# One 128-byte buffer that nothing reads is removed from a one-core transformer block on Trainium2

## The chip, the core and the metric

The kernel runs on one core of one Trainium2 chip. Its metric is the device time of one execution, in microseconds, given as the median of several runs. A profiled execution has a time of its own and a span, which runs from the first to the last profiled instruction of the core.

## What is computed

Two layers of a block over 256 tokens of width 1024, all in float32. Each layer mixes the tokens (twelve heads of dilated attention and eight heads of chunked retention out of one projection of 7424 columns, gated and projected back) and then applies a feed-forward network of width 2816: a dense one in the first layer, eight experts with two chosen per token in the second. Cut to what matters here:

```python
for layer in range(DEPTH):                                  # DEPTH = 2
    sh1, sc1, g1, sh2, sc2, g2 = split(silu(c) @ w_ada[layer] + b_ada[layer], 6)
    h = rms_norm(x, norm_pre_mix[layer]) * (1.0 + sc1) + sh1
    x = x + g1 * rms_norm(token_mixer(h, ...), norm_post_mix[layer])
    h = rms_norm(x, norm_pre_ffn[layer]) * (1.0 + sc2) + sh2
    y = swiglu(h, ...) if layer % 2 == 0 else moe_swiglu(h, ...)   # 8 experts, top 2
    x = x + g2 * rms_norm(y, norm_post_ffn[layer])
def swiglu(h, w_gate, w_up, w_down):
    return (silu(h @ w_gate) * (h @ w_up)) @ w_down
```

## The kernel before

Every weight matrix is cut into slabs of 128 partitions by 2048 float32 (1 MB, 8192 bytes in each partition). SyncE streams the slabs from HBM in an order written out by hand (`static_slabs`, `ffn_order`, `dense_order`) into eleven slots, four in the buffer `raw_a` and seven in `raw_b`; it waits only for a slot to be free. ScalarE rounds a slab to `w_hi` (L553), VectorE subtracts to get the rest `w_lo` (L1326), and both are kept in three slots in the 32-bit format float32r. The activations are split the same way, into pairs `xt_hi`/`xt_lo` (normalised tokens, transposed), `aT_hi`/`aT_lo` (the hidden activations of the feed-forward network, transposed), `xg_hi`/`xg_lo` (the tokens gathered for one expert) and, in `att_parts`, the two parts of the attention output.

TensorE multiplies in `product` (L827 to L829): for each 512 columns of a slab three matmuls, high by high, high by low, low by high. The activation tile of 128 columns (512 bytes per partition) is the stationary operand, which a weight load puts into the array ahead of the matmul; the slab's 512 columns (2048 bytes per partition) are the moving one. Only the first groups of the input projection (L1071 to L1074) turn this round: 128 columns of the slab are stationary and 256 columns of `xt` move. Where two tiles of tokens are worked at once, `product` goes through them in turn. The dense network reads `xt` and `aT` (and `xg` as extra room for two late groups); seven experts ran with one tile, from `xg` and `aT`, and one with two tiles, from `xt` and `aT`. Between groups TensorE also does transposes in plain float32 (L938) and puts an expert's result back (L1251).

The buffers are laid out by `sb`, one after another in the order in which they are declared, each start rounded up to 32 bytes, so a buffer's place depends on the sizes of all those declared ahead of it. `h_nat`, `y_sum`, the buffer of the change and all behind it lie over the buffers of the token mixer, which are no longer used by then; the waits between the two uses are on semaphores, not on places. The starts, in bytes of each partition, with the rest by 512 in brackets:

- `w_hi` 16512 (128), `w_lo` 41088 (128), `raw_a` 65664 (128), `xt_hi` 118912 (128), `xt_lo` 127104 (128), `att_parts` 137952 (224)
- `apart` 158720 (0), `aT_hi` 158848 (128), `aT_lo` 160896 (128), `xg_hi` 162944 (128), `xg_lo` 167040 (128), ten small buffers of the expert choice from 171136, `raw_b` 171904 (384)

A slab's slot is 8192 bytes, a moving operand starts at a multiple of 2048 bytes within it and a stationary tile at a multiple of 512 bytes within its buffer, so each tile's rest by 512 is that of its buffer.

Of the kernel before, what the change touches and what calls it, by code (L numbers as in the profile page):

```python
# [26 lines left out]
P = 128  # L27
# [219 lines left out]
def hybrid_block_kernel(nc, x, c_cols, b_ada, stream, experts, gain_cols, post_mix, post_ffn, w_router, b_router,  # L247
                        mix_table, perm_table, out):
    with ExitStack() as ctx:
        def sb(name, shape, dt=F32, where=ctx):  # L250
            return where.enter_context(nc.sbuf_tensor(name, shape, dt))
# [64 lines left out]
        y_sum = sb("y_sum", [P, TILES, D])  # L316
        att_hi, att_lo = (att_parts[:, i, :, :] for i in range(2))
        act_s, act_m = h_tmp[:, 0, :, :], h_tmp[:, 1, :, :]
        sb("apart", [P, 32])
        aT_hi = sb("aT_hi", [P, TILES, 256], F32R)  # L320
        aT_lo = sb("aT_lo", [P, TILES, 256], F32R)
        xg_hi = sb("xg_hi", [P, KD, P], F32R)
# [1501 lines left out]
```

## Time and profile before

| | |
|---|---|
| median of 3 runs | 1724.92 us (1722.26 to 1725.75) |
| the profiled execution | 1722.26 us |
| its span | 1720.5 us, 20850 instructions |
| outside the span | 1.8 us |
| TensorE (PE) busy | 1642.6 us, 95% of the span |
| VectorE (DVE), ScalarE (ACT), GpSimd (POOL) busy | 1310.1, 945.0, 93.1 us |
| mean granted TensorE clock | 0.983 of full speed |
| read from HBM | 448 MB, 261 GB/s over the span |

PE stands for matmuls, PEld for weight loads, which overlap them. Matmuls are pipelined: the recorded duration of one reaches back into the one before, so the pace of a stretch is read from the distance between starts, not from the durations.

### The profile page before, as it was taken

Reading aid. Unit: us, or ns where it says so; the run is one execution under the profiler, and the core shown is the slowest. Engines: PE = TensorE matmul, PEld = TensorE weight load, DVE = VectorE, ACT = ScalarE, POOL = GpSimd, SP = SyncE. Lnnn points to the kernel's source line nnn. Section 1 sums busy time; section 2 is a strip of 40 time slices with the busy share of each in tenths; the row PEclk is TensorE's granted clock in tenths of the full one; section 3 lists DMA queues with packets and bytes.
Section 4 is the critical chain, followed back from the end, with each engine's and each line's share of the span. In section 5 each row is a group of like instructions: output and inputs, shape, how many; then the busy total and the mean of one; then the engine's idle time right before and its main releaser. Section 6 shows DMA issues by size and latency. Waiting matters only on the chain.

```text
span 1720.5 us, 20850 instructions
## 1 busy us (share of the span) xinstructions
PE 1642.6 (95%) x7944; PEld 1351.0 (79%) x7945; DVE 1310.1 (76%) x1234; ACT 945.0 (55%) x924; POOL 93.1 (5%) x102
## 2 busy tenths in 40 slices
PE   3999999999989999997999999999999999999996
PEld 3877887788878878876887888888788888878884
DVE  7998586888668655767888989888898988855545
ACT  2344554433343445544777767677776767734342
POOL 1006020000000040100000000000000000000000
PEclk9999999999999999996999999999999999999998
DMA  8996434988338634355998989899898989945500
GB/s 329 364 345 217 143 116 188 362 311 319 119 120 336 240 135 141 130 210 211 347 369 314 372 311 368 330 349 373 309 374 310 361 338 348 374 173 183 184 25 26
DMA packets 64744, 450.38 MB, mean 262 GB/s; under 512 B 9106, under 2 KB 9106, under 8 KB 10516
## 3 DMA queue, kind: packets, MB, share of 16 engines
q1 hardware_dynamic: 63956, 449.27, 69.0%
q8 instruction: 45, 0.74, 0.2%
q14 instruction: 39, 0.32, 0.1%
q0 software_dynamic: 704, 0.05, 0.0%
HBM read 448.24 MB, written 1.05 MB: 261 GB/s over the span
## 4 chain that ended last, share of the span: by engine, by line
PE 91%; DVE 6%; ACT 1%; issue 1%; DMA 1%; SPq 0%; POOL 0%; DVEq 0%; ACTq 0%; POOLq 0%
PE ps L827 25%; PE ps L829 25%; PE ps L828 25%; PE ps L1244 2%; PE ps L1251 2%; PE ps L938 2%; DVE w_lo L1326 1%; PE ps L1071 1%; PE ps L1073 1%; PE ps L1074 1%; PE ps L1106 1%; PE ps L870 1%; DMA X<-in_x_dram 1%; PE ps L1097 1%; DVE nat L1341 1%
## 5 line engine op out<-in xcount | busy, mean ns | idle before, releaser
L1326 DVE TENSOR_TENSOR w_lo<-raw_a,w_hi 128x2048 fp32r<-128x2048 f32 x190 | 436.5, 2303 | 157.1 <-ACT w_hi L553 153.9
L1326 DVE TENSOR_TENSOR w_lo<-raw_b,w_hi 128x2048 fp32r<-128x2048 f32 x185 | 423.3, 2291 | 84.0 <-ACT w_hi L553 81.7
L553 ACT ACTIVATE w_hi<-raw_a 128x2048 fp32r<-128x2048 f32 x190 | 362.2, 1911 | 137.0 <-DMA raw_a<-in_stream_dram 69.4
L553 ACT ACTIVATE w_hi<-raw_b 128x2048 fp32r<-128x2048 f32 x185 | 353.9, 1913 | 61.6 <-PE ps L829 61.6
L827 PE MATMUL ps<-w_hi,xt_hi 128*128 128x512 f32 (+1 forms) x864 | 342.6, 397 | 6.1 <-DVE xt_lo L1364 6.1
L829 PE MATMUL ps<-w_hi,xt_lo 128*128 128x512 f32 (+1 forms) x864 | 335.1, 388 | 0.0
L828 PE MATMUL ps<-w_lo,xt_hi 128*128 128x512 f32 (+1 forms) x864 | 334.6, 387 | 0.0
L827 PE MATMUL ps<-w_hi,xg_hi 128*128 128x512 f32 x632 | 258.6, 409 | 1.5 <-DVE xg_lo L1733 1.5
L829 PE MATMUL ps<-w_hi,xg_lo 128*128 128x512 f32 x632 | 247.4, 392 | 0.0
L828 PE MATMUL ps<-w_lo,xg_hi 128*128 128x512 f32 x632 | 246.2, 390 | 0.0
L827 PEld LDWEIGHTS ps<-w_hi,xt_hi 128*128 128x128 f32 x864 | 163.5, 189 | 40.4 <-DVE xt_lo L1364 7.4
L829 PEld LDWEIGHTS ps<-w_hi,xt_lo 128*128 128x128 f32 x864 | 163.3, 189 | 33.7
L828 PEld LDWEIGHTS ps<-w_lo,xt_hi 128*128 128x128 f32 x864 | 163.5, 189 | 31.8 <-issue 1.0
L827 PE MATMUL ps<-w_hi,aT_hi 128*128 128x512 f32 x468 | 183.6, 392 | 1.2 <-ACT acc L799 1.2
L829 PE MATMUL ps<-w_hi,aT_lo 128*128 128x512 f32 x468 | 182.2, 389 | 0.0
L828 PE MATMUL ps<-w_lo,aT_hi 128*128 128x512 f32 x468 | 182.2, 389 | 0.0
L827 PEld LDWEIGHTS ps<-w_hi,xg_hi 128*128 128x128 f32 x632 | 118.6, 188 | 27.2 <-issue 4.5
L828 PEld LDWEIGHTS ps<-w_lo,xg_hi 128*128 128x128 f32 x632 | 119.0, 188 | 26.2 <-issue 3.3
L829 PEld LDWEIGHTS ps<-w_hi,xg_lo 128*128 128x128 f32 x632 | 118.6, 188 | 26.3
L646 ACT ACTIVATE aT_hi<-ps 128x256 fp32r<-128x256 f32 (+1 forms) x97 | 41.6, 429 | 160.9 <-PE ps L938 160.9
L640 ACT ACTIVATE h_tmp<-ps 128x256 f32<-128x256 f32 (+1 forms) x99 | 43.0, 434 | 122.8 <-PE ps L829 122.8
L827 PEld LDWEIGHTS ps<-w_hi,aT_hi 128*128 128x128 f32 x468 | 87.9, 188 | 19.0 <-issue 1.2
(233 smaller groups left out, 1722.0 us busy)
## 6 DMA issues: line engine op xcount, KB each, us to landing
raw_b<-in_experts_dram SPq DMA_DIRECT2D x168, 1024.0 KB, 4.8
raw_a<-in_stream_dram SPq DMA_DIRECT2D x128, 1024.0 KB, 5.5
raw_a<-in_experts_dram SPq DMA_DIRECT2D x98, 1024.0 KB, 4.8
raw_b<-in_stream_dram SPq DMA_DIRECT2D x29, 1024.0 KB, 5.1
table<-in_mix_table_dram SPq DMA_DIRECT2D x2, 576.0 KB, 5.5
X<-in_x_dram SPq DMA_DIRECT2D x1, 1024.0 KB, 10.6
G<-in_post_mix_dram SPq DMA_DIRECT2D x2, 512.0 KB, 5.8
G<-in_post_ffn_dram SPq DMA_DIRECT2D x2, 512.0 KB, 6.8
```

The lines of the kernel that those rows point to most:

```text
L553: act.activation(w_hi[:, at % SPLIT_SLOTS, :], raw(j), ACT.Copy).then_inc(hi_done, 1)
L640: act.activation(act_s[:, 0:tiles, :], v, ACT.Silu).then_inc(s_ready, 1)
L646: act.activation(hi[:, 0:tiles, :], v, ACT.Copy).then_inc(aT_hi_ready, 1)
L827: pe.matmul(o, xh, whi, start=first, stop=False)
L828: pe.matmul(o, xh, wlo, start=False, stop=False)
L829: ins = pe.matmul(o, xl, whi, start=False, stop=last)
L870: ins = pe.transpose(ps(turn_bank(step))[:, i * P:(i + 1) * P], src, ident)
L938: ins = pe.transpose(ps(2 * (q % 2) + t)[:, i * P:(i + 1) * P], act_m[:, t, i * P:(i + 1) * P], ident)
L1071: pe.matmul(o, wh, xt_hi[:, k, :], start=(k == 0 and b % 2 == 0), stop=False, skip_group_check=True)
L1244: ins = pe.matmul(ps(2 + i)[:, kk * P:(kk + 1) * P], h_nat[:, t, k * P:(k + 1) * P], pick[:, t, :], start=(t == 0), stop=(t == 1))
L1251: pe.matmul(ps(6 + i % 2), pickT[:, t * P:(t + 1) * P], y_one[:, half * 512:(half + 1) * 512], start=True, stop=True).then_inc(back_psum, 1)
L1326: dve.tensor_tensor(w_lo[:, a, :], raw(j), w_hi[:, a, :].bitcast(F32), ALU.subtract).then_inc(lo_done, 1)
```

## The change

One declaration is taken out. No instruction reads or writes the buffer `apart`; no instruction, wait, queue or size is changed. What changes is the place of everything declared behind it: `aT_hi`, `aT_lo`, `xg_hi`, `xg_lo`, the ten small buffers and `raw_b` start 128 bytes lower, at 158720 (0), 160768 (0), 162816 (0), 166912 (0), 171008 on, and 171776 (256). All that is declared ahead of it stays.

```diff
         y_sum = sb("y_sum", [P, TILES, D])
         att_hi, att_lo = (att_parts[:, i, :, :] for i in range(2))
         act_s, act_m = h_tmp[:, 0, :, :], h_tmp[:, 1, :, :]
-        sb("apart", [P, 32])
         aT_hi = sb("aT_hi", [P, TILES, 256], F32R)
         aT_lo = sb("aT_lo", [P, TILES, 256], F32R)
         xg_hi = sb("xg_hi", [P, KD, P], F32R)
```

## Rows read from the trace of the kernel before

**Rows 1.** The page: span, and busy time (us, share, instructions) by engine.
```profile
span 1720.5 us, 20850 instructions
PE 1642.6 (95%) x7944; PEld 1351.0 (79%) x7945; DVE 1310.1 (76%) x1234; ACT 945.0 (55%) x924; POOL 93.1 (5%) x102
```

**Rows 2.** The page: the chain that ended last, by engine and by line.
```profile
PE 91%; DVE 6%; ACT 1%; issue 1%; DMA 1%; SPq 0%; POOL 0%; DVEq 0%; ACTq 0%; POOLq 0%
PE ps L827 25%; PE ps L829 25%; PE ps L828 25%; PE ps L1244 2%; PE ps L1251 2%; PE ps L938 2%; DVE w_lo L1326 1%; PE ps L1071 1%; PE ps L1073 1%; PE ps L1074 1%; PE ps L1106 1%; PE ps L870 1%; DMA X<-in_x_dram 1%; PE ps L1097 1%; DVE nat L1341 1%
```

**Rows 3.** Groups by line: the products of moved tiles (count | busy us, mean ns).
```profile
L827 PE MATMUL ps<-w_hi,xg_hi 128*128 128x512 f32 x632 | 258.6, 409 | 1.5 <-DVE xg_lo L1733 1.5
...
L828 PE MATMUL ps<-w_lo,xg_hi 128*128 128x512 f32 x632 | 246.2, 390 | 0.0
L827 PE MATMUL ps<-w_hi,aT_hi 128*128 128x512 f32 x468 | 183.6, 392 | 1.2 <-ACT acc L799 1.2
...
L828 PE MATMUL ps<-w_lo,aT_hi 128*128 128x512 f32 x468 | 182.2, 389 | 0.0
```

**Rows 4.** Stretch 830 to 1290 us: PE, PEld, DVE, ACT, POOL busy, clock, DMA.
```profile
830.00:1290.00 460.00, 460.00 (x2119) 375.40 (x2119) 400.75 (x299) 330.61 (x271) 0.00 (x0) 1.00 0.91 348
```

**Rows 5.** Timeline of PE in one run of an expert (start, duration in us).
```profile
831.79 0.48 PE L827 MATMUL ps<-w_hi,xg_hi 128*128 128x512 f32 x1
832.10 0.40 PE L828 MATMUL ps<-w_lo,xg_hi 128*128 128x512 f32 x1
...
834.19 0.39 PE L828 MATMUL ps<-w_lo,xg_hi 128*128 128x512 f32 x1
...
834.64 0.39 PE L827 MATMUL ps<-w_hi,aT_hi 128*128 128x512 f32 x1
...
839.86 0.39 PE L829 MATMUL ps<-w_hi,xg_lo 128*128 128x512 f32 x1
```

**Rows 6.** Timeline of PE: the attention product, 24 matmuls with tiles from `att_parts`.
```profile
243.43 0.40 PE L828 MATMUL ps<-w_lo,att_parts 128*128 128x512 f32 x1
...
248.35 0.40 PE L828 MATMUL ps<-w_lo,att_parts 128*128 128x512 f32 x1
```

**Rows 7.** Timeline of PE: the retention product that follows, tiles from `xt`.
```profile
253.69 0.48 PE L827 MATMUL ps<-w_hi,xt_hi 128*128 128x512 f32 x1
...
255.37 0.39 PE L828 MATMUL ps<-w_lo,xt_hi 128*128 128x512 f32 x1
...
259.45 0.39 PE L828 MATMUL ps<-w_lo,xt_hi 128*128 128x512 f32 x1
```

**Rows 8.** Timeline of PE: the turned products, slab stationary and 256 columns moving.
```profile
58.17 0.28 PE L1074 MATMUL ps<-xt_hi,w_lo 128*128 128x256 f32 x1
...
63.93 0.28 PE L1074 MATMUL ps<-xt_hi,w_lo 128*128 128x256 f32 x1
```

**Rows 9.** Lines 1326 and 553: duration ns min/median/max, first and last start us.
```profile
L1326 DVE TENSOR_TENSOR w_lo<-raw_a,w_hi x190: 2280/2293/2709, 23.4 to 1696.8; 128x2048 fp32r<-128x2048 f32 x190
L1326 DVE TENSOR_TENSOR w_lo<-raw_b,w_hi x185: 2282/2293/2296, 330.3 to 1681.9; 128x2048 fp32r<-128x2048 f32 x185
...
L553 ACT ACTIVATE w_hi<-raw_a x190: 1892/1911/1923, 20.6 to 1694.8; 128x2048 fp32r<-128x2048 f32 x190
L553 ACT ACTIVATE w_hi<-raw_b x185: 1904/1911/1924, 326.7 to 1679.9; 128x2048 fp32r<-128x2048 f32 x185
```

**Rows 10.** Tile `raw_b`: what its instructions' engines waited for (us, times).
```profile
  ACT w_hi L553: 81.7, 131
  PE ps L829: 61.6, 53
```

**Rows 11.** Waits of SyncE's DMA queue: who waited for whom (us, times, longest).
```profile
SPq L405 <- DVE w_lo L1326: 1253.2, 353, 28.9
```

## The prediction

> **What bounds the kernel now.** I read the page first, from its busy times to the chain of waits, then the groups by line, then the timeline of PE alone. The page shows PE busy for 1642.6 of 1720.5 us [rows 1], and the chain of waits lies on PE for 91% of the span, 75% of it in the three matmuls of `product` [rows 2]. In the middle of the expert stage there is no gap at all: 460.00 us busy in 460.00 us, at a granted clock of 1.00, which is the 2.4 GHz level, while VectorE has 59 us to spare and ScalarE 129 [rows 4]. So the time is the number of matmuls times the distance between their starts, and only what alters that distance can alter the time. The reader should take the distance from the timeline, because a recorded duration of 389 ns [rows 3] holds part of the matmul before.
>
> In the expert run of [rows 5], 36 matmuls long, the first start to the second is 310 ns, then come nine distances in 832.10 to 834.19, 232.2 ns each, and then twenty-five in 834.19 to 839.86, 226.8 ns each. The run goes from `xg` tiles to `aT` tiles and back inside the second part, with the same pace. The `xt` tiles settle at the same pace: eighteen distances in 255.37 to 259.45, 226.7 ns [rows 7]. 512 columns at 2.4 GHz are 213.3 ns, so each settled matmul takes 13.3 ns more than its columns. The turned products show the same surplus with half the columns: forty-eight distances in 58.17 to 63.93 are 120.0 ns, against 106.7 ns of columns [rows 8]. The surplus goes with each matmul and its weight load and not with the columns, so it is where a stationary tile's place could come in.
>
> **Does a tile's place come in?** One product says that it can. The attention product has the same code and order of tiles as the retention product, and its slab lies in the same three slots, but its stationary tiles lie in `att_parts`. Twenty-one distances in 243.43 to 248.35 take 4.92 us, 234.3 ns each, and the pace does not settle to the end of the run [rows 6], where `xt` has settled within eight matmuls [rows 7]. Their durations of 0.40 us against 0.39 us say the same. What differs is the place: `att_parts` starts at 137952, every other float32r tile and every slab at a rest of 128 by 512.
>
> The Trainium skill, page "SBUF — State Buffer", section "Who interferes with whom", gives TensorE two independent read ports, one for the moving operand and one for the weight load, and says "PE and ACT never wait on anyone"; by that rule the sum below is 0 and neither of the two rivals that need an effect of place has any chance. The trace does not agree with the rule as it stands: 234.3 against 226.7 ns with the same code [rows 6, 7].
>
> **The change part by part.** It removes no instruction, wait or transfer, and adds none. It moves six things by 128 bytes.
>
> The stationary tiles `aT` and `xg` come first. 3 x 632 and 3 x 468 matmuls read them, 3300 of 7944 [rows 1, 3] (each of the three lines of `product` has the same count), all on the chain. Their rest by 512 goes from 128 to 0, a place that no float32r tile of the trace has, so the price is bounded from both sides. The upper end is the only other place that has rows: 234.3 - 226.7 = 7.6 ns more for a settled matmul. In a run like that of [rows 5] that is 25 x 7.6 + 9 x (234.3 - 232.2) = 209 ns, and 3300/36 = 92 such runs make 19.2 us. The lower end is the surplus, which is all that a weight load can give back: 3300 x 13.3 ns = 44 us less.
>
> I take 0. Two readings fit the row of `att_parts`. Either the start must be a multiple of 64 or 128 bytes (137952 is a multiple of 32 but not of 64, so its 512 bytes spread over one more piece of that size), or the tile must have the same rest by 512 as the slab that moves past it. The new starts are multiples of 128, indeed of 512, so the first reading puts them beside the tiles that run at 226.7 ns, and the row nearest to them is [rows 7]. I prefer the first reading for two reasons. The loss has the size of one more piece: 64 bytes are sixteen columns, 6.7 ns at 2.4 GHz, against 7.6 ns. And where rows have a choice of offsets between two buffers, they show no difference: VectorE reads `raw_a` at the rest of `w_hi` and `raw_b` 256 bytes off it, both in 2293 ns, and ScalarE takes 1911 ns for both [rows 9]. These are other engines, so the second reading stays open.
>
> Next `raw_b`. Its readers' medians do not depend on the offset [rows 9]; should they cost 10 ns more or less each, VectorE's spare 59 us in 460 [rows 4] covers 185 x 10 ns = 1.9 us. Its loads land at a start that is now a multiple of 256. Faster loads give nothing: no instruction on `raw_b` waits for a transfer, only for ScalarE and PE [rows 10], and the queue spends 1253 us waiting for VectorE to free slots [rows 11]. Slower ones would first eat that wait. Price 0, with no end of the range.
>
> The ten small buffers, and the writes of `aT` and `xg` by ScalarE and VectorE, cost 0: the same instructions of the same size, with nothing else queued behind them. The moved buffers sit over mixer buffers whose last reader is ordered by semaphores, so no wait gets later: 0.
>
> **The sum.** 1722.26 (1720.5 of span and 1.8 around it) + 0 = 1722.3 us. The profiled execution is the lowest of the three runs, 2.7 us under their median; a median is what will be compared, so I carry the 0 to it: 1724.9 us. The runs spread over 3.5 us, 0.2% of the time, and that is about what can be told from no change.
>
> **The rivals.** Slower, because the distance to the slab decides. Its place is the weight load of `aT` and `xg` tiles, read while the slab streams past; it decides if a rest of 0 against the slab's 128 never settles, as 224 against 128 does not. For it: [rows 6] is the only row with a tile off the slab's rest, and it is slow for the whole run. Against it: that tile is also the only one that is not a multiple of 64. Price +19.2 us: 1741.5 on the profiled execution, 1744 us by the median. A mild form, in which only the settling gets longer, lies between.
>
> Faster, because the equal rests are what costs the 13.3 ns. If tile and slab at the same rest meet in the same part of the memory, moving the tiles away frees some of the surplus. For it: every settled row has equal rests and the same 13.3 ns [rows 5, 7, 8]. Against it: the one unequal row is slower, not faster [rows 6]. No row tells how much; the middle of 0 and 44 gives -22 us, 1703 us.
>
> Nothing is moved in effect. If places matter only by pieces up to 128 bytes, the removal does nothing; this is the forecast itself. Loads of `raw_b` that run faster end there too.
>
> **How the numbers follow.** No change 0.53, slower by the distance 0.34, faster by it 0.13. Within 0.2% comes from the first case, less a little for a mild form of the second: faster 0.13, same 0.51, slower 0.36. The likeliest case alone spans 1721 to 1728 us. To leave out no more than 2 in 10 the range must take in the slower case with its price of 19 us and a few us of spread: 1720 to 1748. The faster case and the far tail stay outside.
>
> **What would show it.** In the profile after, the timeline of an expert run should again settle at 226.7 ns after about ten matmuls, with 389 ns as the median duration for `aT` and `xg`, and with 234.3 ns still for `att_parts`. If the slower rival is right, the groups of `aT` and `xg` show 395 to 400 ns, `xt` in the dense network stays at 387 to 390, and the expert stage grows by about 2 us per expert. If the faster one is right, the same groups fall below 389 ns and the chain shifts from PE towards VectorE. Any change in which the pace of these 3300 matmuls is as before and the time is not would prove the prediction wrong in another place: the slabs of `raw_b`, seen as waits for a transfer.

## The result

| | us |
|---|---|
| before, median of 6 runs | 1726.06 (1722.26 to 1727.25) |
| after, median of 6 runs | 1741.03 (1739.74 to 1746.39) |
| ratio after / before | 1.0086, 95% interval 1.0073 to 1.0100 |
| profiled execution after, its span | 1740.05, 1738.2 |

The kernel became slower by 15.0 us (1741.03 - 1726.06). The forecast of no change was wrong. The slower rival, the distance to the slab, is what happened, at 15 us instead of its 19.2.

The lines of the changed kernel are one lower than before: `product` is L826 to L828, the split is L552 and L1325. First the page: span, busy times, the chain by engine and by line, as in [rows 1, 2].

```profile
span 1738.2 us, 20850 instructions
PE 1660.9 (96%) x7944; PEld 1357.8 (78%) x7945; DVE 1310.2 (75%) x1234; ACT 943.8 (54%) x924; POOL 93.0 (5%) x102
...
PE 91%; DVE 6%; ACT 1%; issue 1%; DMA 1%; SPq 0%; POOL 0%; DVEq 0%; ACTq 0%; POOLq 0%
PE ps L826 26%; PE ps L828 25%; PE ps L827 25%; PE ps L1243 2%; PE ps L1250 2%; PE ps L937 2%; DVE w_lo L1325 1%; PE ps L1070 1%; PE ps L1072 1%; PE ps L1073 1%; PE ps L869 1%; PE ps L1105 1%; DMA X<-in_x_dram 1%; PE ps L1096 1%; DVE nat L1340 1%
```

The same number of matmuls keeps PE busy for 18.3 us longer (1660.9 - 1642.6), VectorE, ScalarE and GpSimd work as long as before to within 1.2 us, and the chain still lies on PE for 91%. So no other engine became the bound and no new wait came in; the matmuls themselves take more time. The groups by line (count | busy us, mean ns) say which ones, against [rows 3]:

```profile
L826 PE MATMUL ps<-w_hi,xt_hi 128*128 128x512 f32 (+1 forms) x864 | 344.9, 399 | 5.9 <-DVE xt_lo L1363 5.8
...
L827 PE MATMUL ps<-w_lo,xt_hi 128*128 128x512 f32 (+1 forms) x864 | 336.2, 389 | 0.0
L826 PE MATMUL ps<-w_hi,xg_hi 128*128 128x512 f32 x632 | 260.7, 412 | 1.7 <-DVE xg_lo L1732 1.7
...
L827 PE MATMUL ps<-w_lo,xg_hi 128*128 128x512 f32 x632 | 249.1, 394 | 0.0
L826 PE MATMUL ps<-w_hi,aT_hi 128*128 128x512 f32 x468 | 186.6, 399 | 1.2 <-ACT acc L798 1.2
L827 PE MATMUL ps<-w_lo,aT_hi 128*128 128x512 f32 x468 | 185.0, 395 | 0.0
```

On the low slab, where the mean holds no start of a run, `xg` went from 390 to 394 ns and `aT` from 389 to 395; `xt`, which didn't move, went from 387 to 389, most of it because 12 of its 864 matmuls there, in place of 7, ran wholly or in part at 1.2 GHz and took over 450 ns (more on the clock under "Still open"). A mean duration reaches back into the matmul before, so the pace itself comes from the timeline of PE (start, duration). The first stretch is an expert's run of 36, of the same pattern as in [rows 5]; the second a dense run of 72, 24 with `xt`, 24 with `aT` and 24 with `xt` again. In both one slab follows another with no gap.

```profile
845.61 0.39 PE L827 MATMUL ps<-w_lo,xg_hi 128*128 128x512 f32 x1
...
847.70 0.39 PE L827 MATMUL ps<-w_lo,xg_hi 128*128 128x512 f32 x1
...
853.51 0.39 PE L828 MATMUL ps<-w_hi,xg_lo 128*128 128x512 f32 x1
...
331.58 0.39 PE L826 MATMUL ps<-w_hi,xt_hi 128*128 128x512 f32 x1
...
334.07 0.40 PE L828 MATMUL ps<-w_hi,xt_lo 128*128 128x512 f32 x1
...
337.09 0.39 PE L826 MATMUL ps<-w_hi,aT_hi 128*128 128x512 f32 x1
...
339.65 0.40 PE L828 MATMUL ps<-w_hi,aT_lo 128*128 128x512 f32 x1
...
342.62 0.39 PE L826 MATMUL ps<-w_hi,xt_hi 128*128 128x512 f32 x1
...
345.12 0.39 PE L828 MATMUL ps<-w_hi,xt_lo 128*128 128x512 f32 x1
```

In the expert run the nine distances from 845.61 to 847.70 are 232.2 ns, exactly as before; but the twenty-five that follow, to 853.51, are 232.4 ns, where [rows 5] had 226.8. The run no longer settles. The dense run shows the cause's reach within one run: eleven distances with `xt` are 226.4 ns (334.07 - 331.58 = 2.49 us), eleven with `aT` 232.7 (2.56), and eleven with `xt` again 227.3 (2.50). The engine, the slabs and the clock are the same; only the stationary tile has changed.

Below, "settled pace" is the mean distance between starts from the thirteenth matmul of a run on, over the whole trace. The trace holds starts to 1 ns, finer than the lines shown. Before it is 226.67 ns for `aT`, `xg` and `xt` and 234.55 for `att_parts`; after it is 232.8 for `aT`, 233.0 for `xg`, 226.7 for `xt` in runs of its own and 227.2 where a run mixes it with `aT`, and 234.55 for `att_parts`. With the unsettled starts of the runs included, `aT` goes from 227.04 to 232.64 ns over 1378 distances and `xg` from 228.63 to 232.45 over 1732: 7.7 + 6.6 = 14.3 us, against the 15.0 between the medians.

In the stretch of [rows 4] the engine is as full as before:

```profile
830.00:1290.00 460.00, 460.00 (x2089) 370.95 (x2088) 394.23 (x294) 324.67 (x267) 0.00 (x0) 1.00 0.90 341
```

460.00 us busy of 460 at the same granted clock of 1.00, but 2089 matmuls instead of 2119. A view of busy shares alone would show nothing here. The queue that fetches the slabs only waits longer for VectorE than in [rows 11]:

```profile
SPq L404 <- DVE w_lo L1325: 1269.7, 353, 28.8
```

Could another engine or a DMA, reading or writing beside the moved tiles, be what slows TensorE? One place answers it. At 490 us the same twelve matmuls with `xg` tiles, well inside a run, go by while nothing else on the core works (columns as in [rows 4]; first before, then after):

```profile
490.42:492.91 2.49, 2.49 (x12) 2.06 (x11) 0.00 (x0) 0.00 (x0) 0.00 (x0) 1.00 0.00 0
492.13:494.70 2.57, 2.57 (x12) 2.07 (x11) 0.00 (x0) 0.00 (x0) 0.00 (x0) 1.00 0.00 0
```

The windows run from the first start to the last: eleven distances of 226.4 ns before and 233.6 after, with VectorE, ScalarE, GpSimd and the DMA engines at 0.00. The loss is there without them, so it lies within TensorE's own work.

### The profile page after: what moved, and what is told of

Same layout as the page of the kernel before. It is cut to its first block, busy times and chain, and to the rows that moved or that the text cites. A ratio compares the mean times of both kernels' runs of the same rounds, so it can differ in the third digit from the quotient of the medians.

```text
span 1738.2 us, 20850 instructions
## 1 busy us (share of the span) xinstructions
PE 1660.9 (96%) x7944; PEld 1357.8 (78%) x7945; DVE 1310.2 (75%) x1234; ACT 943.8 (54%) x924; POOL 93.0 (5%) x102
## 4 chain that ended last, share of the span: by engine, by line
PE 91%; DVE 6%; ACT 1%; issue 1%; DMA 1%; SPq 0%; POOL 0%; DVEq 0%; ACTq 0%; POOLq 0%
PE ps L826 26%; PE ps L828 25%; PE ps L827 25%; PE ps L1243 2%; PE ps L1250 2%; PE ps L937 2%; DVE w_lo L1325 1%; PE ps L1070 1%; PE ps L1072 1%; PE ps L1073 1%; PE ps L869 1%; PE ps L1105 1%; DMA X<-in_x_dram 1%; PE ps L1096 1%; DVE nat L1340 1%
## 5 line engine op out<-in xcount | busy, mean ns | idle before, releaser
L1325 DVE TENSOR_TENSOR w_lo<-raw_a,w_hi 128x2048 fp32r<-128x2048 f32 x190 | 436.6, 2303 | 165.3 <-ACT w_hi L552 163.8
L1325 DVE TENSOR_TENSOR w_lo<-raw_b,w_hi 128x2048 fp32r<-128x2048 f32 x185 | 423.3, 2292 | 91.5 <-ACT w_hi L552 90.9
L552 ACT ACTIVATE w_hi<-raw_a 128x2048 fp32r<-128x2048 f32 x190 | 362.1, 1910 | 146.1 <-DMA raw_a<-in_stream_dram 73.2
L552 ACT ACTIVATE w_hi<-raw_b 128x2048 fp32r<-128x2048 f32 x185 | 353.8, 1913 | 66.1 <-PE ps L828 66.1
L826 PE MATMUL ps<-w_hi,xt_hi 128*128 128x512 f32 (+1 forms) x864 | 344.9, 399 | 5.9 <-DVE xt_lo L1363 5.8
L828 PE MATMUL ps<-w_hi,xt_lo 128*128 128x512 f32 (+1 forms) x864 | 336.7, 390 | 0.0
L826 PE MATMUL ps<-w_hi,xg_hi 128*128 128x512 f32 x632 | 260.7, 412 | 1.7 <-DVE xg_lo L1732 1.7
L828 PE MATMUL ps<-w_hi,xg_lo 128*128 128x512 f32 x632 | 250.2, 396 | 0.0
L826 PEld LDWEIGHTS ps<-w_hi,xt_hi 128*128 128x128 f32 x864 | 164.7, 191 | 39.9 <-DVE xt_lo L1363 6.8
L828 PEld LDWEIGHTS ps<-w_hi,xt_lo 128*128 128x128 f32 x864 | 164.1, 190 | 34.0
L826 PE MATMUL ps<-w_hi,aT_hi 128*128 128x512 f32 x468 | 186.6, 399 | 1.2 <-ACT acc L798 1.2
L828 PE MATMUL ps<-w_hi,aT_lo 128*128 128x512 f32 x468 | 184.5, 394 | 0.0
L826 PEld LDWEIGHTS ps<-w_hi,xg_hi 128*128 128x128 f32 x632 | 119.5, 189 | 29.3 <-issue 3.8
L828 PEld LDWEIGHTS ps<-w_hi,xg_lo 128*128 128x128 f32 x632 | 119.0, 188 | 27.6
L826 PEld LDWEIGHTS ps<-w_hi,aT_hi 128*128 128x128 f32 x468 | 88.3, 189 | 21.0 <-issue 1.2
```

Of the source, the lines that this page charges most:

```text
L552: act.activation(w_hi[:, at % SPLIT_SLOTS, :], raw(j), ACT.Copy).then_inc(hi_done, 1)
L826: pe.matmul(o, xh, whi, start=first, stop=False)
L828: ins = pe.matmul(o, xl, whi, start=False, stop=last)
L1325: dve.tensor_tensor(w_lo[:, a, :], raw(j), w_hi[:, a, :].bitcast(F32), ALU.subtract).then_inc(lo_done, 1)
```

## The experiments

Each was timed in turns with the kernel before. The tiles' place is given as the distance of their rest from the slabs' rest.

**Place or distance?** After the change the tiles lie at a rest of 0, where no tile was before, and 128 bytes below the slabs. Two kernels separate these two. The first takes the changed kernel and moves the slabs and `xt`, and what is declared between them, to 0 as well:

```diff
+        gains = sb("gains", [P, LAYERS * 2, KD])
+        shift = sb("shift", [P, LAYERS * 2, KD])
+        scale = sb("scale", [P, LAYERS * 2, KD])
         w_hi = sb("w_hi", [P, SPLIT_SLOTS, SLAB], F32R)
...
-        gains = sb("gains", [P, LAYERS * 2, KD])
-        shift = sb("shift", [P, LAYERS * 2, KD])
-        scale = sb("scale", [P, LAYERS * 2, KD])
         ssum = sb("ssum", [P, TILES])
```

> The small buffers gains, shift and scale (384 bytes) are declared ahead of w_hi in the changed kernel, so that the slabs, xt, aT and xg all start at a rest of 0 by 512. Distance theory (a stationary tile settles at 226.7 ns only if its rest by 512 is that of the slab that moves past it): everything settles at 226.7 ns again, time as before, 1726 us. Absolute theory (a tile must start at an odd multiple of 128 bytes): aT and xg stay near 233 ns and the xt products, some 2340 matmuls, join them at about 5 ns more each, 1741 + 12 = 1753 us.

Measured: 1724.96 us, ratio to before 0.9988 (0.9971 to 1.0005). The timeline of an expert's run of 36, and of the attention product:

```profile
847.71 0.39 PE L827 MATMUL ps<-w_lo,xg_hi 128*128 128x512 f32 x1
...
853.37 0.39 PE L828 MATMUL ps<-w_hi,xg_lo 128*128 128x512 f32 x1
...
242.65 0.39 PE L827 MATMUL ps<-w_lo,att_parts 128*128 128x512 f32 x1
...
247.54 0.40 PE L827 MATMUL ps<-w_lo,att_parts 128*128 128x512 f32 x1
```

Twenty-five distances in 5.66 us, 226.4 ns: the tiles are at 0 as in the changed kernel, and the loss is gone. `att_parts` stays where it was but the slabs moved, and its twenty-one distances go from 234.3 ns [rows 6] to 232.9 (4.89 us). The second kernel makes the same move of slabs and `xt` in the kernel before, so that `aT` and `xg` keep their old rest of 128 and lose its equality:

```diff
+        gains = sb("gains", [P, LAYERS * 2, KD])
+        shift = sb("shift", [P, LAYERS * 2, KD])
+        scale = sb("scale", [P, LAYERS * 2, KD])
         w_hi = sb("w_hi", [P, SPLIT_SLOTS, SLAB], F32R)
...
         sb("apart", [P, 32])
         aT_hi = sb("aT_hi", [P, TILES, 256], F32R)
```

> The same three buffers ahead of w_hi in the kernel before: slabs and xt at a rest of 0, aT and xg keep their places at 128. Distance theory: xt settles at 226.7 ns, aT and xg do not and take about 233 ns, 1741 us as in the changed kernel. Absolute theory: aT and xg settle, xt does not, about 12 us over the kernel before, 1738 us. The timeline tells them apart, the time does not.

Measured: 1740.56 us, ratio 1.0089 (1.0063 to 1.0114), the loss of the change without the change. The same expert run:

```profile
847.40 0.39 PE L828 MATMUL ps<-w_lo,xg_hi 128*128 128x512 f32 x1
...
853.21 0.40 PE L829 MATMUL ps<-w_hi,xg_lo 128*128 128x512 f32 x1
```

5.81 us for twenty-five, 232.4 ns. A rest of 128 that was fast is now slow, and a rest of 0 that was slow is fast: the place alone decides nothing, the distance does.

**Which of the moved things?** The next moves `raw_b` as the change does (with five small buffers ahead of it) but not `aT` and `xg`, and the one after it `aT` alone.

```diff
-        one_hot = sb("one_hot", [P, TILES, 2, EXPERTS])
...
+        one_hot = sb("one_hot", [P, TILES, 2, EXPERTS])
```

(taken from ahead of `raw_b` to behind it)

> One part of the change alone: in the kernel before, one_hot (128 bytes) is declared behind raw_b, so raw_b starts 128 bytes lower, at 171776, and aT and xg stay. Both theories of the stationary tile: no change, 1726 us within 0.2%. If the slabs' slots carry part of the 15 us (the readers or the loads of raw_b): up to 1730 us, with longer instructions of VectorE or ScalarE on raw_b or waits for its transfers.

Measured: 1726.27 us, ratio 0.9999 (0.9984 to 1.0015), settled pace of `aT` and `xg` 226.67 ns. `raw_b` has no part in it.

```diff
-        sb("apart", [P, 32])
         aT_hi = sb("aT_hi", [P, TILES, 256], F32R)
         aT_lo = sb("aT_lo", [P, TILES, 256], F32R)
+        sb("apart", [P, 32])
         xg_hi = sb("xg_hi", [P, KD, P], F32R)
```

> The other part split: apart is declared between aT_lo and xg_hi, so only aT moves to a rest of 0, and xg and raw_b stay. Both theories of the stationary tile: aT at about 233 ns, xg at 226.7 ns once it has settled, and about half of the loss, 1404 matmuls by 5.6 ns = 8 us, plus some ns for each return to xg: 1734 to 1736 us. If the loss came from another moved buffer: 1726 us.

Measured: 1736.76 us, ratio 1.0068 (1.0042 to 1.0093). The groups by line:

```profile
L828 PE MATMUL ps<-w_lo,xg_hi 128*128 128x512 f32 x632 | 246.2, 390 | 0.0
...
L828 PE MATMUL ps<-w_lo,aT_hi 128*128 128x512 f32 x468 | 184.8, 395 | 0.0
```

`aT` alone has the changed kernel's 395 ns, `xg` the 390 of before. That is 11 of the 15 us with 1404 of the 3300 matmuls, more than their share of the count: the `xg` tiles that follow a stretch of `aT` need several matmuls to settle anew, so their mean over the whole trace is 229.9 ns against 228.6 before.

**Which distances?** Two kernels first: the tiles 128 bytes above the slab instead of below it, and 64 below.

```diff
-        sb("apart", [P, 32])
+        logits = sb("logits", [P, TILES, EXPERTS])
+        best = sb("best", [P, TILES, 8])
+        best_i = sb("best_i", [P, TILES, 8], U32)
+        best_f = sb("best_f", [P, TILES, 8])
         aT_hi = sb("aT_hi", [P, TILES, 256], F32R)
```

> The changed kernel with four of the small buffers (logits, best, best_i, best_f) declared ahead of aT_hi: the aT and xg tiles start at a rest of 256 by 512, 128 bytes above the slabs' 128, where the changed kernel has them 128 below. If only an equal rest gives the short distance, aT and xg again settle near 232.8 ns, xt stays at 226.7, and the time is 1740 us (ratio 1.008). If what matters is the rest by 256 of the sum or the side on which the tile lies, so that +128 is another case than -128, aT and xg settle elsewhere: at 226.7 ns the time would be 1725 us. If the multiples of 64 bytes decided, 1725 us too.

Measured: 1739.11 us, ratio 1.0081 (1.0064 to 1.0097); settled 232.8 ns for `aT`, 233.0 for `xg`. 128 above costs what 128 below costs.

```diff
-        sb("apart", [P, 32])
+        sb("apart", [P, 16])
```

> The kernel before with the unused buffer at 64 bytes instead of 128: aT and xg at a rest of 64, 64 bytes below the slabs' 128. If any unequal rest costs the same, 232.8 ns settled and 1740 us (ratio 1.008). If the cost grows with the distance, about half of it: 229.7 ns and 1732 us. If places less than 128 bytes apart count as equal, 226.7 ns and 1725 us.

Measured: 1727.02 us, ratio 1.0010 (0.9995 to 1.0026). An expert's run:

```profile
845.61 0.39 PE L828 MATMUL ps<-w_lo,xg_hi 128*128 128x512 f32 x1
...
851.33 0.39 PE L829 MATMUL ps<-w_hi,xg_lo 128*128 128x512 f32 x1
```

5.72 us, 228.8 ns, between the two paces; settled it is 228.9. By the means over the whole trace (`aT` 228.93 ns, `xg` 229.08) that is 1.9 x 1378 + 0.45 x 1732 = 3.4 us, and the time can't be told from before. It looked like a cost that grows with the distance, and the next three kernels tested this.

```diff
-        sb("apart", [P, 32])
+        sb("apart", [P, 48])
```

> The kernel before with the unused buffer at 192 bytes: aT and xg at a rest of 192, 64 bytes above the slabs' 128, between the equal place (226.7 ns) and that of att_parts (96 above, 234.3 ns). If any unequal rest costs, between 232 and 235 ns settled and 1739 to 1744 us (ratio 1.008 to 1.011). If the cost grows with the distance, about 231 ns and 1735 us. If places less than 128 bytes apart on one side count as equal, 1725 us.

Measured: 1742.20 us, ratio 1.0097 (1.0080 to 1.0114); settled 233.3 ns. An expert's run:

```profile
845.78 0.40 PE L828 MATMUL ps<-w_lo,xg_hi 128*128 128x512 f32 x1
...
851.61 0.39 PE L829 MATMUL ps<-w_hi,xg_lo 128*128 128x512 f32 x1
```

5.83 us for twenty-five, 233.2 ns, at a start that is a multiple of 64.

```diff
-        sb("apart", [P, 32])
+        sb("apart", [P, 24])
```

> The kernel before with the unused buffer at 96 bytes: aT and xg at a rest of 96, 32 bytes below the slabs' 128, halfway between the equal place (226.7 ns) and 64 below (228.9 ns on the mean, measured). If the cost below the slab grows with the distance, about 227.8 ns, and a time of 1725 to 1729 us. If only multiples of 64 are good places, 233 ns or more and 1740 us.

Measured: 1740.57 us, ratio 1.0101 (1.0078 to 1.0123).

```profile
846.88 0.40 PE L828 MATMUL ps<-w_lo,xg_hi 128*128 128x512 f32 x1
...
852.71 0.40 PE L829 MATMUL ps<-w_hi,xg_lo 128*128 128x512 f32 x1
```

5.83 us, 233.2 ns: 32 bytes off the equal place cost more than 64, so a cost that grows with the distance is out.

```diff
-        sb("apart", [P, 32])
+        sb("apart", [P, 8])
```

> The kernel before with the unused buffer at 32 bytes: aT and xg at a rest of 32, 96 bytes below the slabs' 128, halfway between 64 below (228.9 ns) and 128 below (232.8 ns). If the cost below the slab grows with the distance, about 231 ns and 1732 to 1736 us. If only multiples of 64 are good places, 233 ns or more and 1740 us.

Measured: 1743.17 us, ratio 1.0111 (1.0088 to 1.0134); settled 233.3 ns for `aT`, 233.2 for `xg`.

**By 512 or by 256?** The prediction counted rests by 512, as the tiles are 512 bytes long. This kernel puts the tiles 256 bytes from the slab (slabs and `xt` moved to 0 as in the first experiment, and):

```diff
+        logits = sb("logits", [P, TILES, EXPERTS])
+        best = sb("best", [P, TILES, 8])
+        best_i = sb("best_i", [P, TILES, 8], U32)
+        best_f = sb("best_f", [P, TILES, 8])
         aT_hi = sb("aT_hi", [P, TILES, 256], F32R)
```

> The changed kernel with gains, shift and scale declared ahead of w_hi (slabs and xt at a rest of 0 by 512) and the four small buffers declared ahead of aT_hi (aT and xg at a rest of 256): the tiles lie 256 bytes from the slabs' rest. If the rest by 256 is what has to be equal, aT and xg settle at 226.7 ns and the time is 1725 us. If the rest by 512 is, they settle near 233 ns and the time is 1740 us (ratio 1.008).

Measured: 1724.33 us, ratio 1.0000 (0.9985 to 1.0015). An expert's run:

```profile
843.53 0.39 PE L827 MATMUL ps<-w_lo,xg_hi 128*128 128x512 f32 x1
...
849.20 0.39 PE L828 MATMUL ps<-w_hi,xg_lo 128*128 128x512 f32 x1
```

5.67 us, 226.8 ns, as at equal rests; settled 226.67. What has to be equal is the rest by 256. All settled paces in `product`, by the tile's rest less the slab's, by 256:

| distance | 0 | 32 | 64 | 96 | 128 | 160 (-96) | 192 (-64) | 224 (-32) |
|---|---|---|---|---|---|---|---|---|
| settled pace, ns | 226.7 | not run | 233.3 | 234.6 | 232.8 | 233.3 | 228.9 | 233.3 |

96 is `att_parts` in the kernel before; 224 was taken twice, with `aT` and `xg` at 32 below (233.3) and with `att_parts` and the slabs at 0 (233.4 in the first experiment), and two different tiles give the same number.

**Was that what slowed the attention product?** The prediction's only evidence was `att_parts`. Here it starts at the slabs' rest, and nothing else moves that `product` reads:

```diff
-        ssum = sb("ssum", [P, TILES])
-        var = sb("var", [P, TILES])
-        std = sb("std", [P, TILES])
...
         att_parts = sb("att_parts", [P, 2, 2, T], F32R)
+        ssum = sb("ssum", [P, TILES])
+        var = sb("var", [P, TILES])
+        std = sb("std", [P, TILES])
```

> The kernel before with three small buffers declared behind att_parts, which so starts at a rest of 128 by 512, equal to the slabs', instead of 224. If the distance to the slab is what made its matmuls slow, the attention product settles at 226.7 ns instead of 234.3, within some ten matmuls, and the product gets 0.1 to 0.2 us shorter in each place: a time of 1724 to 1726 us that can't be told from before (ratio 0.999 to 1.001). If something else of that product (its code or its neighbours) made it slow, it stays at 234 ns.

Measured: 1724.96 us, ratio 0.9992 (0.9982 to 1.0001). The attention product in the timeline:

```profile
243.64 0.48 PE L827 MATMUL ps<-w_hi,att_parts 128*128 128x512 f32 x1
...
246.25 0.39 PE L829 MATMUL ps<-w_hi,att_parts 128*128 128x512 f32 x1
...
248.97 0.39 PE L829 MATMUL ps<-w_hi,att_parts 128*128 128x512 f32 x1
```

Twelve distances from 246.25 to 248.97 are 226.7 ns, where [rows 6] never settled. Its 48 matmuls (two layers) are too few to show in the time: 44 distances x 6.3 ns (234.27 - 228.00 on the mean) = 0.28 us.

**Is the slab the partner?** In all kernels so far the slabs kept the rest of `xt`. The last one moves the low slabs and `xt`, with `raw_a` and the other buffers between them, by 128 bytes and leaves the high slabs, `aT`, `xg` and `att_parts`:

```diff
         w_hi = sb("w_hi", [P, SPLIT_SLOTS, SLAB], F32R)
+        gains = sb("gains", [P, LAYERS * 2, KD])
         w_lo = sb("w_lo", [P, SPLIT_SLOTS, SLAB], F32R)
...
-        gains = sb("gains", [P, LAYERS * 2, KD])
         shift = sb("shift", [P, LAYERS * 2, KD])
```

> The kernel before with one small buffer (gains, 128 bytes) declared between w_hi and w_lo: the low slabs and xt go to a rest of 256, the high slabs, aT and xg stay at 128. Of three matmuls on aT or xg two then stream a slab at the tile's own rest and one a slab 128 bytes off it; for xt it is one and two. If the slab that moves is the partner, and each matmul beside an unequal one pays its own 6 ns, aT and xg settle on a mean near 228.7 ns and xt near 230.7, and the time is 1738 to 1743 us (ratio 1.009). If it is the high slab alone that counts, aT and xg stay at 226.7, xt goes to 233, and the time is 1741 us. If the partner is not the slab but xt, or the part of memory that xt takes, aT and xg go to 233 ns and xt stays at 226.7: 1740 us.

Measured: 1739.87 us, ratio 1.0068 (1.0051 to 1.0085). Timeline of the retention product (96 matmuls with `xt`), then an expert's run:

```profile
257.95 0.39 PE L827 MATMUL ps<-w_hi,xt_hi 128*128 128x512 f32 x1
...
276.95 0.40 PE L829 MATMUL ps<-w_hi,xt_lo 128*128 128x512 f32 x1
...
852.71 0.39 PE L828 MATMUL ps<-w_lo,xg_hi 128*128 128x512 f32 x1
...
858.25 0.39 PE L828 MATMUL ps<-w_lo,xg_hi 128*128 128x512 f32 x1
```

For `xt` 83 distances in 19.00 us, 228.9 ns; in the expert's run 24 distances in 5.54 us, 230.8 ns. Over the whole trace `aT` and `xg` settle at 231.8 where they mix in the experts and `aT` at 233.6 in the dense network. All three expectations miss by their sizes. But the case that the partner is `xt` or its part of memory is out, as `xt` itself became slower; so is the high slab alone, as `aT` and `xg`, still equal to it, became slower too. `att_parts`, which neither moved nor reads `xt`, went from 234.55 to 231.45 ns. What touches all of them is the slab that streams. (`raw_a` moved too, but `raw_b`, moved by the same 128 bytes above, left every pace as it was, and in the quiet stretch at 490 us nothing reads a raw slab.) Only the sum over a mixed sequence is not additive: one unequal slab in three costs `aT` and `xg` 5.1 to 6.9 ns (231.8 and 233.6 less 226.7), two in three cost `xt` 2.2 (228.9 less 226.7).

This run also holds the only other distance for the turned products, where the slab is stationary and 256 columns of `xt` move. Two of three of them now have their operands 128 bytes apart, against [rows 8]:

```profile
58.14 0.28 PE L1074 MATMUL ps<-xt_hi,w_lo 128*128 128x256 f32 x1
...
63.82 0.28 PE L1074 MATMUL ps<-xt_hi,w_lo 128*128 128x256 f32 x1
```

Forty-eight distances in 5.68 us are 118.3 ns, at a granted clock of 1.00, where [rows 8] has 120.0. They became shorter. So equal rests are the best of the places run for the form that `product` has, and not for every form.

## Why the prediction was wrong, step by step

**The bound, and distances between starts as the measure: right.** The loss is in those distances, 14.3 of 15.0 us; busy share, granted clock and chain of the expert stretch are as before.

**A stationary tile's place comes in: right.** The rows of `att_parts` [rows 6] were evidence of exactly the mechanism that came. That the surplus of 13.3 ns is the part that a place can give back is seen only in the turned products, whose surplus went from 13.3 to 11.6 ns (118.3 - 106.7).

**The reading of those rows, "I take 0": here it failed.** Of the two readings that fitted, the text took the one in which the start must be a multiple of 64 or 128 bytes, and set the price of `aT` and `xg` to nothing. The runs refute it three times: at a rest of 0, a multiple of 512, the tiles are slow with the slabs at 128 and fast with the slabs at 0; at 128 they are fast or slow in the same way; and at 64 above the slab, a multiple of 64, they settle at 233.3 ns. The other reading, written down as the slower rival, holds in all of them, with the rest by 256 in place of 512.

The two reasons for the choice were weak in different ways. That one piece more, 6.7 ns, is near 7.6 ns spoke for neither reading: the losses at the other five unequal distances go from 2.2 to 6.7 ns, and at 64 above the slab, a multiple of 64 that needs no more pieces, 6.6 ns are lost all the same. And the rows of `raw_a` and `raw_b` [rows 9] were of other engines, as the text itself said; beyond that, the two buffers lie 256 bytes apart by 512, and 256 is a distance at which TensorE shows no loss either. The row could not have spoken for or against any rule by 256.

**The rival's price, 19.2 us, was mis-sized.** It took the 7.6 ns of `att_parts`, 96 bytes above the slab; 128 below costs 6.1 (232.8 - 226.7). Its own sum with this term, the first nine distances unchanged at 232.2 as the timeline has them, is 92 x 25 x 6.1 ns = 14.0 us, against 15.0 measured.

**The faster rival is out for the tiles of this change.** In `product` equal rests are the shortest pace of the seven distances run. Its idea, that tile and slab moved apart free some of the surplus, shows only in the turned products: 1.7 ns of each, in one run. What the surplus is stays open.

**`raw_b`, the small buffers and the waits at 0: right.** `raw_b` moved without the tiles changes nothing (0.9999), its readers' medians in the changed kernel are 2293 and 1911 ns as before, and no wait for a transfer took the chain.

**The rule of the Trainium skill** weighed there, page "SBUF — State Buffer", section "Who interferes with whom", gives TensorE one read port for the moving operand and an independent one for the weight load. The traces agree with it as far as other engines go: at 490 us, with all of them idle, the paces are those of the busy stretches. Within TensorE they don't: with the same instructions, 226.7 or 233 ns according to how far the stationary tile lies from the slab that streams.

**Still open.** What inside TensorE ties the tile to the slab; why the pace at 64 below is 228.9 ns when at 32 and 96 below it is 233.3; why a mixed sequence is not the sum of its parts; and why the turned products gained. The 3.5 us of the 17.8 between the two profiled executions (1740.05 - 1722.26) that the paces' 14.3 don't hold are, by estimate, the clock: in 240 to 260, 500 to 520 and 720 to 740 us the granted clock was 0.91, 0.85 and 0.91 after, and 1.00, 0.91 and 1.00 before. Length times missing clock makes 4.8 us; the first 100 us, at 0.98 after and 0.97 before, give 1 us back. Executions of one kernel differ in the same way: the kernel before took 1721.13 us at a mean granted clock of 0.985 and 1734.12 at 0.977.

## What to carry to other kernels

A buffer that nothing reads can carry time by where it puts the buffers behind it: before taking one out, or adding one, compare the rests by 256 of stationary tiles and of the operand that streams past them. For products of this form (a tile of 128 columns, 512 columns moving, float32r) keep them equal; for another form measure it, as the turned products went the other way. When one slow row has two explanations, ask which rows could tell them apart, and whether the row one leans on (here two buffers 256 bytes apart) could have shown the effect at all. Measure a loss of this kind by the distance between starts after the twelfth matmul of a run: busy shares and the chain stay as they were.

## What was not expected of the hardware

The period is 256 bytes, half a tile's length in a partition (226.67 ns at 256 as at 0). The loss is a change of rhythm and not a fixed addition: at equal places the starts settle to distances of 226 and 227 ns within about ten matmuls, 64 below they repeat 226, 229, 232, 64 above 236 and 231 or 233, 233, 234, and in the changed kernel one run of each expert with one tile goes on with about 237 and 229 in turn to its end. And a tile that nobody touched gets another pace when the slab that streams past it moves: `att_parts` at one place has 234.55, 233.4 or 231.45 ns.
